# Setup of a hybrid attention layer: modulation with c stationary, x in 16 KB runs, modulated chunks kept on chip

## The edit

Modulation: the two columns of c become the stationary operand and w_ada streams in 512 columns; the result lies in two rows, is copied out of PSUM, and its shift and scale parts are turned back by 16 small transposes. The gate part stays a row and is stored in one piece. The load of c and the first two blocks of w_ada are issued first. x is loaded with one DMA a chunk, four whole rows to a partition, 16 KB in one run; the evacuation of the transposes writes with a stride that puts the rows back in order. The eight chunks lie in the three buffers UR and in the w_ada memory, and are stored to utp only after the last chunk is turned; the first three visits of the main loop find their chunks in UR. WX, the bias strips and every load from utp wait for the last store. The strips (loads, mask, exponential) and the layer-norm rows come in the main loop, the strips at steps 18 to 36.

```diff
-            WA = [sb1("WA%d" % i, [128, 3072]) for i in range(4)]
+            WA = sb1("WA", [128, 4 * 3072])
+            WAb = WA.bitcast(BF16)
...
-            maskw = sb1("maskw", [128, 384])
-            BWf = sb1("BWf", [128, 8 * 384])
...
+            def chunk(c, dc, n=1):
+
+                if c < 3:
+                    return UR[FIRST.index(c)][:, dc * 512:(dc + n) * 512]
+                return WAb[:, (c - 3) * 4096 + dc * 512:(c - 3) * 4096 + (dc + n) * 512]
+
+            def turned(c, dc):
+
+                if c < 3:
+                    return dap(UR[FIRST.index(c)], dc * 512, [[4096, 128], [1, 4], [4, 128]])
+                return dap(WAb, (c - 3) * 4096 + dc * 512, [[4 * 6144, 128], [1, 4], [4, 128]])
...
             def setup_sp(sp):
-                for dst, src in ((cT, cT_d.ap()), (identf, ident_d.ap()), (bcol, bcol_d.ap()),
+                sp.dma_start(out=cT[:], in_=cT_d.ap()).then_inc(S['cT'], 16)
+                for dc in range(2):
+                    sp.dma_start(out=WA[:, dc * 3072:(dc + 1) * 3072], in_=wada_d.ap()[dc * 128:(dc + 1) * 128, :]).then_inc(S['wa%d' % dc], 16)
+                for dst, src in ((identf, ident_d.ap()), (bcol, bcol_d.ap()),
...
                                  (BDst, bd_d.ap()[:, 0:384]),
-                                 (lng_bc, dap(lng_d, 0, [[0, 128], [1, 1024]])),
-                                 (lnb_bc, dap(lnb_d, 0, [[0, 128], [1, 1024]]))):
+                                 (bgate2, dap(bgate_d, 0, [[0, 2], [1, 1024]]))):
                     sp.dma_start(out=dst[:], in_=src).then_inc(S['const'], 16)
-                for dc in range(8):
+                for dc in range(2, 8):
                     if dc >= 4:
                         sp.wait_ge(S['mod'], dc - 3)
-                    sp.dma_start(out=WA[dc % 4][:], in_=wada_d.ap()[dc * 128:(dc + 1) * 128, :]).then_inc(S['wa%d' % (dc % 4)], 16)
-                sp.dma_start(out=BWf[:], in_=bw_d.ap()).then_inc(S['strips'], 16)
-                sp.dma_start(out=maskw[:], in_=maskw_d.ap()).then_inc(S['strips'], 16)
-                sp.wait_ge(S['modd'], 1)
-                for b in range(2):
-                    sp.dma_start(out=dap(gate_d, b * 1024, [[1, 128], [128, 8]]), in_=gcol[:, b * 8:(b + 1) * 8],
-                                 allow_slow_non_contiguous=True).then_inc(S['gst'], 16)
+                    k = dc % 4
+                    sp.dma_start(out=WA[:, k * 3072:(k + 1) * 3072], in_=wada_d.ap()[dc * 128:(dc + 1) * 128, :]).then_inc(S['wa%d' % k], 16)
+                sp.wait_ge(S['gatd'], 1)
+                sp.dma_start(out=gate_d.ap(), in_=mrow[:, 2048:3072]).then_inc(S['gst'], 16)
+                sp.wait_ge(S['tr'], 8)
                 for c in range(8):
                     sp.wait_ge(S['ud'], c + 1)
                     sp.wait_ge(S['ua'], c + 1)
-                    sp.dma_start(out=utp_d.ap()[c * 128:(c + 1) * 128, :], in_=UR[c % 3][:]).then_inc(S['up%d' % (c % 3)], 16)
-                for i in range(3):
-                    sp.wait_ge(S['up%d' % i], 16 * ((10 - i) // 3))
-                sp.wait_ge(S['gst'], 32)
+                    sp.dma_start(out=utp_d.ap()[c * 128:(c + 1) * 128, :], in_=chunk(c, 0, 8)).then_inc(S['up'], 16)
+                sp.wait_ge(S['gst'], 16)
...
                         pool.wait_ge(S['tr'], c - 1)
-                    for i in range(4):
-                        pool.dma_start(out=xst[c % 2][:, i * 1024:(i + 1) * 1024],
-                                       in_=xp_d.ap()[(4 * c + i) * 128:(4 * c + i + 1) * 128, :]).then_inc(S['xc%d' % (c % 2)], 16)
+                    pool.dma_start(out=xst[c % 2][:, 0:4096], in_=dap(xp_d, c * 512 * 1024, [[4096, 128], [1, 4096]])).then_inc(S['xc%d' % (c % 2)], 16)
...
+                act.wait_ge(S['cT'], 16)
+                act.activation(out=sc[:], in_=cT[:], func=AF.Silu).then_inc(S['aset'], 1)
                 act.wait_ge(S['const'], NCONST)
-                act.activation(out=sc[:], in_=cT[:], func=AF.Silu).then_inc(S['aset'], 1)
...
+                act.wait_ge(S['mod'], 8)
+                act.copy(out=mrow[:, 1024:2048], in_=psA[0:2, 1024:2048]).then_inc(S['mra'], 1)
                 act.wait_ge(S['modd'], 1)
                 act.wait_ge(S['pset'], 3)
                 for c in range(8):
                     act.wait_ge(S['tr'], c + 1)
-                    if c >= 3:
-                        act.wait_ge(S['up%d' % (c % 3)], 16 * (c // 3))
-                        act.wait_ge(S['vp'], c - 2)
                     for dc in range(4, 8):
-                        ins = act.activation(out=UR[c % 3][:, dc * 512:(dc + 1) * 512], in_=psA_b[:, dc * 512:(dc + 1) * 512],
+                        ins = act.activation(out=turned(c, dc), in_=dap(psA_b, dc * 512, [[4096, 128], [128, 4], [1, 128]]),
                                              func=AF.Identity, bias=shf[:, dc:dc + 1], scale=s1p[:, dc:dc + 1])
                     ins.then_inc(S['ua'], 1)
                     act.wait_ge(S['vp'], c + 1)
                     act.copy(out=dap(VA, c * 4 * 130, [[RING * 130, 128], [130, 4], [1, 128]]),
                              in_=dap(psB, 512, [[1536, 128], [128, 4], [1, 128]])).then_inc(S['vd'], 1)
                     if c == 0:
-                        act.wait_ge(S['mod'], 10)
+                        act.wait_ge(S['mod'], 11)
                         act.activation(out=TH[:], in_=psC[:], func=AF.Tanh, scale=0.5).then_inc(S['as'], 1)
-                    if c == 4:
-                        act.wait_ge(S['bwd'], 1)
-                        act.activation(out=EW[:], in_=BWf[:], func=AF.Exp).then_inc(S['ewa'], 1)
...
             def setup_pe(pe):
                 pe.wait_ge(S['aset'], 1)
                 for dc in range(8):
                     pe.wait_ge(S['wa%d' % (dc % 4)], 16 * (dc // 4 + 1))
-                    for fc in range(24):
-                        ins = pe.matmul(out=psC[:, fc * 2:fc * 2 + 2], lhsT=WA[dc % 4][:, fc * 128:(fc + 1) * 128],
-                                        rhs=sc[:, dc * 2:dc * 2 + 2],
-                                        start=(dc == 0 and fc == 0), stop=(dc == 7), skip_group_check=True)
+                    for n in range(6):
+                        out = psA[0:2, n * 512:(n + 1) * 512] if n < 4 else psB[0:2, (n - 4) * 512:(n - 3) * 512]
+                        o = (dc % 4) * 3072 + n * 512
+                        ins = pe.matmul(out=out, lhsT=sc[:, dc * 2:dc * 2 + 2], rhs=WA[:, o:o + 512], start=(dc == 0), stop=(dc == 7))
                     ins.then_inc(S['mod'], 1)
                 pe.wait_ge(S['iset'], 3)
+                pe.wait_ge(S['mrd'], 1)
+                pe.wait_ge(S['mra'], 1)
+                for fc in range(16):
+                    ins = pe.transpose(out=psC[:, fc * 2:fc * 2 + 2], in_=mrow[:, fc * 128:(fc + 1) * 128], identity=identf[0:2, 0:2])
+                ins.then_inc(S['mod'], 1)
 
                 def turn(c):
-                    pe.wait_ge(S['xc%d' % (c % 2)], 64 * (c // 2 + 1))
+                    pe.wait_ge(S['xc%d' % (c % 2)], 16 * (c // 2 + 1))
...
+                    pe.wait_ge(S['gatd'], 1)
                     pe.wait_ge(S['kd'], c)
-                    k_matmuls(pe, psB[:, 0:512], Wkv, UR[c % 3]).then_inc(S['kp'], 1)
+                    k_matmuls(pe, psB[:, 0:512], Wkv, chunk(c, 0, 8)).then_inc(S['kp'], 1)
                     pe.wait_ge(S['vd'], c)
-                    v_matmuls(pe, psB[:, 512:1024], UR[c % 3], range(4)).then_inc(S['vp'], 1)
...
                 dve.wait_ge(S['mod'], 8)
+                dve.tensor_copy(out=mrow[:, 0:1024], in_=psA[0:2, 0:1024]).then_inc(S['mrd'], 1)
+                dve.tensor_tensor(out=mrow[:, 2048:3072], in0=psB[0:2, 0:1024], in1=bgate2[:], op=ALU.add).then_inc(S['gatd'], 1)
+                dve.wait_ge(S['mod'], 9)
                 for b in range(2):
                     dve.tensor_tensor(out=shf[:, b * 8:(b + 1) * 8], in0=psC[:, b:16:2], in1=bcol[:, 0:8], op=ALU.add)
-                    dve.scalar_tensor_tensor(out=s1p[:, b * 8:(b + 1) * 8], in0=psC[:, 16 + b:32:2], scalar=1.0,
-                                             in1=bcol[:, 8:16], op0=ALU.add, op1=ALU.add)
-                for b in range(2):
-                    ins = dve.tensor_tensor(out=gcol[:, b * 8:(b + 1) * 8], in0=psC[:, 32 + b:48:2], in1=bcol[:, 16:24], op=ALU.add)
+                    ins = dve.scalar_tensor_tensor(out=s1p[:, b * 8:(b + 1) * 8], in0=psC[:, 16 + b:32:2], scalar=1.0,
+                                                   in1=bcol[:, 8:16], op0=ALU.add, op1=ALU.add)
                 ins.then_inc(S['modd'], 1)
...
                     dve.wait_ge(S['tr'], c + 1)
-                    if c >= 3:
-                        dve.wait_ge(S['up%d' % (c % 3)], 16 * (c // 3))
-                        dve.wait_ge(S['vp'], c - 2)
                     for dc in range(4):
-                        ins = dve.tensor_scalar(out=UR[c % 3][:, dc * 512:(dc + 1) * 512], in0=psA_b[:, dc * 512:(dc + 1) * 512],
```

(105 more changed lines are left out.)

## What the kernel has to compute

```python
def hybrid_layer(x, c, ...):
    mod = jax.nn.silu(c) @ w_ada + b_ada              # [B, 3072]
    shift, scale, gate = jnp.split(mod, 3, axis=-1)
    u = x * (1.0 + scale[:, None]) + shift[:, None]   # [B, S, 1024]
    proj = u @ w_in                                   # w_in 1024 x 3328
    qa, ka, va, ga, qb, kb, vb, gb = jnp.split(proj, SPLIT_OFFSETS, axis=-1)
    oa = window_gqa(qa, ka, va, sink, rel_bias) * jax.nn.silu(ga)      # window of 128
    ob = diff_attention(qb, kb, vb, lq1, lk1, lq2, lk2, subln_w, rel_bias, lambda_init) * jax.nn.silu(gb)
    h = jnp.concatenate([oa, ob], axis=-1) @ w_out
    return layer_norm(ALPHA * x + gate[:, None] * h, ln_g, ln_b)
```

## Where the time went without the edit

| what | value |
|---|---|
| time, median of 3 runs | 3229.14 us (3223.97 to 3472.84) |
| the profiled execution: time, and span of its slowest core | 3222.94 us, 3221.4 us |
| busy: TensorE, ScalarE, VectorE | 89%, 74%, 39% of the span |
| granted TensorE clock, mean of the cores | 0.974 to 0.977 of full speed |
| modulation matmuls | 28.7 to 110.8 us |
| first transposes of a chunk | 110.6 us |
| TensorE busy and granted clock, 20 to 100 us | 71.3 of 80 us, 1.00 |
| TensorE busy and granted clock, 145 to 160 us | 4.06 of 15 us, 0.50 |
| DMA share, 145 to 160 us and 160 to 175 us | 1.03, 1.02 |
| main loop's first loads of weights issued | 232.4 us |
| TensorE's wait for WX in the main loop | 1.1 us |

### Profiler output for the unedited kernel

How to read it: one execution, slowest core, us unless ns; L and a number is a source line. 1 busy time by engine, 2 the same in 40 slices (tenths; PEclk the granted TensorE clock), 3 DMA queues, 4 the chain that set the end, 5 groups by cost and what they waited for, 6 DMA issues and landing times.

```text
span 3221.4 us, 76829 instructions; the slowest of 8 cores (3210.6 to 3221.4 us)
## 1 busy us (share of the span) xinstructions
PE 2864.9 (89%) x30560; PEld 1838.0 (57%) x30560; DVE 1256.8 (39%) x2458; ACT 2379.2 (74%) x2303; POOL 322.7 (10%) x408
## 2 busy tenths in 40 slices
PE   6669989889898989879999999999999889889885
PEld 6545555555555556546665665655665555555552
DVE  0022444453534344453445444255222443142344
ACT  0037877878787878768887888877888777868882
POOL 3020001000011000120011111011000000020011
PEclk9889999999999999999999999999999999989998
DMA  9466225132333223233244333343532122142222
GB/s 236 52 160 120 82 75 127 33 83 63 86 81 83 81 77 78 45 134 114 108 126 133 114 114 108 126 129 124 125 117 61 68 81 69 49 153 68 71 71 94
DMA packets 123452, 315.80 MB, mean 98 GB/s; under 512 B 46048, under 2 KB 72032, under 8 KB 101216
## 3 DMA queue, kind: packets, MB, share of 16 engines
q1 hardware_dynamic: 72160, 272.07, 24.1%
q0 software_dynamic: 50944, 38.81, 9.7%
HBM read 286.72 MB, written 62.92 MB: 109 GB/s over the span
## 4 chain that ended last, share of the span: by engine, by line
PE 67%; ACT 10%; issue 8%; DVE 7%; DMA 1%; POOL 0%; DVEq 0%; ACTq 0%; POOLq 0%; SPq 0%
PE ps_psB L1096 25%; PE ps_psA L1057 15%; PE ps_psC L1130 8%; ACT sb_PT L1211 7%; PE ps_psC L1139 6%; PE ps_psC L1167 5%; PE ps_psC L684 5%; ACT sb_PT L1209 2%; DVE sb_PT L1312 1%; ACT sb_PT L1199 1%; DVE sb_PT L1299 1%; DMA sb_WX<-w_in 1%; DVE sb_PT L1330 1%; PE ps_psC L1148 1%; PE ps_psA L1046 1%
## 5 line engine op out<-in xcount | busy, mean ns | idle before, releaser
L1096 PE MATMUL ps_psB<-sb_VA,sb_PT 128*128 128x129 bf16 x16384 | 1109.0, 221 | 17.7 <-DVE sb_PT L1330 13.6
L1096 PEld LDWEIGHTS ps_psB<-sb_VA,sb_PT 128*128 128x128 bf16 x16384 | 937.1, 98 | 302.0 <-issue 294.5
L1209 ACT ACTIVATE sb_PT<-ps_psA,sb_cfar 128x1024 bf16<-128x1024 f32 x640 | 712.9, 1114 | 252.8 <-PE ps_psA L1057 249.8
L1057 PE MATMUL ps_psA<-sb_QT,sb_KT 64*128 64x512 bf16 x4096 | 703.1, 383 | 108.3 <-ACT sb_PT L1211 88.3
L1211 ACT ACTIVATE sb_PT<-ps_psA,sb_cfar 128x1024 bf16<-128x1024 f32 x640 | 710.8, 1111 | 0.0
L1209 ACT ACTIVATE sb_PT<-ps_psA,sb_farS 128x1024 bf16<-128x1024 f32 x384 | 427.9, 1114 | 158.8 <-PE ps_psA L1057 158.3
L1057 PEld LDWEIGHTS ps_psA<-sb_QT,sb_KT 64*128 64x128 bf16 x4096 | 201.9, 93 | 540.9 <-issue 478.6
L1211 ACT ACTIVATE sb_PT<-ps_psA,sb_farS 128x1024 bf16<-128x1024 f32 x384 | 426.0, 1109 | 0.0
L1199 ACT ACTIVATE sb_PT<-ps_psA 128x1536 bf16<-128x1536 f32 (+1 forms) x96 | 137.6, 1433 | 127.4 <-PE ps_psA L1046 127.4
L1139 PE MATMUL ps_psC<-sb_UR,sb_WX 128*128 128x512 bf16 (+1 forms) x880 | 217.7, 378 | 13.2 <-DVE sb_GT L1259 4.3
L1130 PE MATMUL ps_psC<-sb_UR,sb_Wqg 128*128 128x512 bf16 x752 | 197.9, 389 | 16.1 <-DVE sb_QT L1252 14.4
(11 more groups left out here) (113 smaller groups left out, 2173.2 us busy)
## 6 DMA issues: line engine op xcount, KB each, us to landing
sb_UR<-uts SPq DMA_DIRECT2D x89, 1024.0 KB, 4.9
sb_UR<-utp SPq DMA_DIRECT2D x49, 1024.0 KB, 4.9
sb_XBF<-xs POOLq DMA_DIRECT2D x64, 256.0 KB, 9.2
uts<-sb_UR SPq DMA_DIRECT2D x16, 1024.0 KB, 8.1
sb_Z<-xp SPq DMA_DIRECT2D x32, 512.0 KB, 5.9
yp<-sb_Z SPq DMA_DIRECT2D x32, 512.0 KB, 3.0
sb_WA<-w_ada SPq DMA_DIRECT2D x8, 1536.0 KB, 17.0
ot<-sb_OS SPq DMA_DIRECT2D x96, 128.0 KB, 1.7
```

Of the source, the lines that this page charges most:

```text
L1057: ins = pe.matmul(out=psA[:, s * 1024 + m * 512:s * 1024 + (m + 1) * 512], lhsT=KT[m * 64:(m + 1) * 64, pos * 128:(pos + 1) * 128], rhs=QT ...
L1096: ins = pe.matmul(out=psB[:, o:o + 129], lhsT=PT[n % 2][:, c0:c0 + 128], rhs=VA[:, pos * 130:pos * 130 + 129], start=(st.first and s == 0 ...
L1209: act.activation(out=PT[n % 2][:, 0:1024], in_=psA[:, 0:1024], func=AF.Exp, bias=bias).then_inc(S['xa'], 1)
```

## Timing with the edit

Run time went up by 1.4%.

The kernel became slower: 3272.49 us in the median against 3227.82 us for the kernel before on the same chip, a ratio of 1.0137 with a 95% interval of 1.0113 to 1.0161. The profiled execution took 3269.93 us, its slowest core 3268.4 us, at a granted clock of 0.970 to 0.974. In some executions, whatever the kernel, the cores of one die ran at a lower granted clock and the time was longer; the ratios, and times given in pairs or as a range, leave these out, and a time called a median is over all executions.

The account below looks back on a forecast made before the run. Before the main loop the kernel was taken as bound one thing at a time, modulation and chunk phase by transfers after the change. 3229 - 40 - 35 + 17 + 3 = 3174 us, stated as 3172, range 3145 to 3202.

Parts of the forecast that it names:

- Modulation: Before the main loop: w_ada transfers set the pace, 4.3 us a block; ends at 70 us, not 111, 40 off.
- Strided writes: Writes to the chunks, named only as a cost on top of the slower case's 3255 us, with no size.
- Chunk phase: Before the main loop: bound by transfers; stores and gate writes leave, x loads and TensorE work stay; 35 us off.
- Stores and WX: WX waits for the deferred stores, 4 to 5 us each; TensorE stalls about 17 us.
- Strips in the main loop: Strip work inside the main loop costs 3 us more.
- Slower case: Whole kernel, chance 0.03: wide matmuls cost like narrow, x loads stay slow, WX stalls 25 us or more; about 3255 us.

## Looking back

### Why the prediction was wrong

**The cause of the outcome.** The evacuation of the transposed chunks writes SBUF in steps of four elements of 2 bytes, to put the rows of a 16 KB load back in order. Inside the main loop that makes the VectorE instruction 1407 ns long instead of 537, 128 times; TensorE cannot start the next piece of filler before it ends, and stands 77.3 us for it in all, where the kernel before has no such wait. With only the strided write and the 16 KB load of the sample chunks added to the kernel before, it took 3299.51 us in the median, 2.4% more; with the main loop's write contiguous again in the changed kernel, the 16 KB load kept and the rows left out of order, it took 3191.14 us in the median, 1% under the kernel before. Setup's lead of 43.1 us, less 7.4 us of longer waiting for WX and 77.3 us for the evacuation, makes a loss of 42 us; between the medians 45 were measured.

**The step that failed.** The prediction, 3172 us in a range of 3145 to 3202, had no term for the evacuations at all. It added up modulation, chunk phase, WX and strips. Strided writes were named only as something on top of a slower case, without a size, and as writes to the chunks of the setup. They cost most where the diff is two lines long and far from the setup, in the sample part of the main loop, which the prediction does not mention: 77 us. The forecast went the wrong way because of this term: without it in the main loop the kernel took 3191 us, inside the range. That it fell inside is in part the width of the range: the terms of the sum make a gain of 55 us, and this kernel had a lead of 35 us over the one before, since the chunk phase brought 29 us less than said and the wait for WX took 10 us less.

**Modulation: right in size, not in what sets the pace.** It said that the end of modulation would move from 111 to 70 us, 40 us off the path, with the transfers of w_ada setting the pace at 4.3 us a block. The last matmuls end at 70.6 us and the first transposes come 37.4 us earlier, at 73.3. But of TensorE's four waits for w_ada, 24.5 us in all, 13.8 are the wait before the first matmul. From there to the end are 56.8 us, of which TensorE worked 46 and waited 10.7; where it did not wait, a block took it 5.15 us. So it was TensorE's own work in the main and the transfers beside it. The 40 us have two parts: modulation starts at 13.84 us instead of 28.72, with c and the first blocks of w_ada issued first, which the prediction gave no term of its own, and takes 56.8 us instead of 82.06.

**Chunk phase: mis-sized.** It said 35 us less, since transfers bound the phase. Transfers did leave the path, but the first filler matmul came 43 us earlier, of which 37.4 are modulation's: the phase itself brought 6 us. What stands in its place is a chain within each chunk, 5.05 us of evacuation, 3.57 of transposes, 2.52 of K and 1.80 of V, 13.64 us with the gaps. Most of the miss is again the strided write: with the stride on the read side ScalarE's four instructions took 2.80 us, a chunk 10.4 us, and the main loop began another 23 us earlier, so that the phase brought 29 us of the 35. ScalarE's part is 2.25 of the 3.24 us a chunk; K's matmuls took 1.73 us instead of 2.52, at a mean granted clock of 0.84 of full speed over the chunk instead of 0.75, with TensorE busy for 6.88 of 10.40 us instead of 7.88 of 13.64.

**Stores and WX: mechanism right, size too large.** It said that the WX load would come late behind the deferred stores and hold up TensorE for 17 us. It did, for 8.5 us, against 1.1 before, so 7.4 more. The eight stores took 28.6 us from the first issue at 171.53 us to the last landing at 200.1, that is 3.6 us each and not 4 to 5, a size for which the prediction named no row. With the stride on the read side, where the setup was faster still, the same wait was 12.7 us.

**Strips in the main loop: right in being small.** It said 3 us. With the sample write contiguous the lead was 34.7 us at the first use of WX and 34.4 us at the second store of a sample chunk, so the strips in between cost nothing that shows.

**Slower case.** It said that the kernel would be slower if wide float32 matmuls cost as much as the narrow ones, x loads stayed slow and WX stalled for 25 us. The wide matmuls took 46 us against 82, TensorE had no wait for x, and WX stalled it for 8.5 us; the kernel was slower all the same.

### What to carry to other kernels

A new access pattern on an evacuation is a term of the sum like any other: price every instruction whose pattern a diff touches by its count in the whole program, not only in the stage that the change is about. Here 64 such instructions lay in the setup, 32 on each of two engines, and 128 sat in the main loop, between TensorE and the one PSUM tile that its filler goes through. Of the two ways tried here to reorder rows on the way from PSUM to SBUF, reading with the stride and writing in order took 3185 us and the other 3272.

A phase that stops being bound by transfers is bound by the next chain. Before crediting the whole wait, add up one round of that chain from the rows: here it was 13.6 us a chunk, and the phase gave 6 us, though TensorE had stood 26.90 us for one load; with a chain of 10.4 us it gave 29.

### What the runs showed of the hardware

Evacuation of 128x512 bf16 from PSUM to SBUF, medians:

| pattern | VectorE | ScalarE |
|---|---|---|
| read and written in order | 537 ns | 784 ns |
| written 4 elements (8 bytes) apart | 1407 ns | 1457 ns |
| read 128 elements (256 bytes) apart, written in order | 804 ns | 782 ns |

VectorE's figures are those of the main loop, ScalarE's those of the setup, where VectorE's strided write took 1382 ns. 512 elements in 537 ns are 1.05 ns an element, in 1407 ns 2.75 ns and in 1457 ns 2.85 ns. So the write with a step costs both engines about the same an element. Steps other than four elements were not tried, and how the price goes with the step is open. The read with a step is free on ScalarE and costs VectorE 0.27 us.

The Trainium skill, page "SBUF — State Buffer", section "Specifications (TRN2)", gives SBUF cachelines of 16 bytes, with the note "need ≥2 hits per line for full bandwidth; each cross to a new line pays a penalty". A step of 8 bytes has two hits in each 16-byte line, and by the first half of that note the strided write would have run at full bandwidth, and the kernel would have taken no more than the 3191 us that it took with the sample write in order. The trace differs for writes of bf16 by VectorE and ScalarE: 1407 ns against 537, and 1457 against 784. The second half goes the measured way: this write comes to a new line with every second element, and one in order with every eighth. The measurement decides here.
